# Trunk decoder on one core: x on another queue, folded memory squares, transposed last x, and a reordered layer border

## The chip, the cores and the metric

One core of one Trainium2 chip runs the whole program. The metric is device time in microseconds (us), the median of several executions. Engines are named by what they do: TensorE (PE in the rows; PEld is its weight load), VectorE (DVE), ScalarE (ACT), GpSimd (POOL) and SyncE (SP, which only issues transfers here).

## The reference, cut to what matters

The program computes a two-layer trunk over 256 positions of 1024 features.

```python
for l in range(DEPTH):                       # DEPTH = 2
    h = rmsnorm(x, ln_mix[l])
    ... = split(h @ w_in[l])                 # three token mixers and gates
    x = x + mixed @ w_out[l]
    x = x + memory_cross_attention(rmsnorm(x, ln_xq[l]), rmsnorm(mem, ln_xkv[l]), ...)
    x = x + peer_ffn(rmsnorm(x, ln_ffn[l]), ...)
return rmsnorm(x, ln_final)
```

`mem` holds 256 memory tokens; the squares for its norm do not depend on the layer. `peer_ffn` multiplies the normed tokens with a table of 16384 experts, applies gelu and gates, and multiplies with a second table. The kernel does this densely: 128 tiles "up" (expert table u) and 128 tiles "down" (expert table v).

## The kernel before

All weights arrive as a stream of 128x1024 tiles (512 KB each) in a ring of four slots. A "group" is four such tiles. ScalarE rounds a tile to its high part (`high_part`, L880), GpSimd or VectorE subtracts to get the low part (L413, L1394 `low_whole`, L1888 `low_part`), and TensorE multiplies with the three products high*high, high*low and low*high. Every engine has its own program, written out by hand, and runs it strictly in order; semaphores tie the programs together. `ev(name, n, per)` waits for a count that grows by `per` each layer, and `used(g, s)` waits until TensorE is through with slot s of group g.

The order of the work around the change is as follows.

- **Start.** SP issues the transfers of lb and smalls, of ring slot 0, the four parts of x, ring slot 1, three constants, and ring slots 2 and 3 (L331 to L345). VectorE waits for lb, makes a few tiny operations on it, ScalarE takes an Exp of it (L891) and a Sqrt on one column that only loads the Sqrt table (L892). Then ScalarE rounds slot 0 and, part by part, makes x times the gain (`unscaled_high`, L900) and its squares (L895). VectorE makes the low halves (L1399). TensorE runs 24 matmuls on zeros (L427) until the data come, then the first tile of the projection, then the sums of squares (`rms_pairs`, L446).
- **Memory squares, layer 0 only.** ScalarE squares `mem` (L1047). TensorE sums the squares over features and partitions with eight f32 matmuls against ones (`rms_sums`, L437) between the tiles of G_HI and G_HG. ScalarE takes the root (L1064). At the same place the window attention runs: VectorE `window_softmax` makes scores, two maxima and tiny operations on them (L1559 to L1566, the last of which sets `win_max`), ScalarE takes the exponentials (`window_exp`, L1029), VectorE normalises, TensorE turns the result (`window_turn`, L612). ScalarE must also free TensorE's two output banks (`evac`, L955; `evac_pair`, L984 and L986).
- **Last x.** Before the downs of each layer TensorE writes zeros into four banks (L836), into which all downs of the layer accumulate. In the last layer it adds x with sixteen f32 matmuls against the identity (L840), so that the final norm can be taken from the banks.
- **Downs.** The main part has 32 "up" tiles that alternate with 32 "down" tiles (`up_wide`, L791 and L792; `down`, L849). The tail has 96 downs. A down is 12 matmuls of 512 columns: for each half t of the tokens, three products, each for both halves of the columns. Its left operand is made by VectorE (`multiply`, L1914), ScalarE (`gated_high`, L1275) and VectorE (`gated_low`, L1920), one tile ahead.
- **Layer border.** After the tail ScalarE rounds slots 0 and 1 of the next layer, loads the Sqrt table (L1318), rounds slot 2, and copies three of the four banks (`y_out`, L1321). VectorE makes the low parts of slots 0 to 2, waits for the last down and copies the fourth bank (L1990). TensorE turns the rows back to features (L870), VectorE adds them to x (L1995), and the unscaled norm of the next layer begins as at the start.
- **End.** ScalarE squares and sums each half of the tokens (L1331), takes a root (L1334), VectorE inverts it (L1979) and scales the rows (L1982), SP stores them (L401).

## Time and profile before

| what | value |
|---|---|
| device time, median of 3 runs (lowest to highest) | 2448.22 us (2447.94 to 2448.79) |
| span of the profiled execution | 2446.1 us |
| what lies around the span | 2.1 us |
| TensorE busy | 2416.2 us, 99% |
| VectorE, ScalarE, GpSimd busy | 67%, 54%, 45% |

The span is counted from the first to the last instruction in the trace. TensorE is busy nearly always, so what counts are the few places in which it waits, and what is executed on TensorE itself.

### The profile page before, as it was taken

What the parts mean: (1) busy time and instruction counts of PE and PEld (TensorE: products, weight loads), DVE (VectorE), ACT (ScalarE), POOL (GpSimd) and SP (SyncE); (2) the same over time, 40 slices, a digit from 0 to 9 for tenths busy, and PEclk for the clock granted to TensorE, in tenths of its full rate; (3) what the DMA queues carried; (4) which work ended last, traced back from release to release, by engine and by line L of the source; (5) the groups of instructions that cost most, each with busy time, mean ns of one, the idle gap of its engine ahead of it and who ended that gap; (6) DMA issues with size and microseconds to landing.
All of it is one profiled execution on the core that took longest, in us unless ns stands there. A gap on an engine that the chain in (4) does not pass through costs nothing.

```text
span 2446.1 us, 44260 instructions
## 1 busy us (share of the span) xinstructions
PE 2416.2 (99%) x16080; PEld 2215.1 (91%) x16080; DVE 1637.6 (67%) x3205; ACT 1318.5 (54%) x2060; POOL 1097.9 (45%) x452
## 2 busy tenths in 40 slices
PE   9999999999999999999999999999999999999999
PEld 8999988999999888888889998889999998888887
DVE  7465734788995556777674557347799945567776
ACT  5575545555555555555554655555555545555454
POOL 5865776787774000000067657677877730000000
PEclk9999999999999999999999999999999999999999
DMA  6543454456767667777654435444566676677775
GB/s 231 172 134 118 170 190 144 158 180 200 258 235 250 211 206 225 247 243 241 207 186 157 139 131 170 164 164 156 186 213 242 239 248 204 204 226 243 247 241 170
DMA packets 186557, 486.13 MB, mean 199 GB/s; under 512 B 14272, under 2 KB 80832, under 8 KB 181824
## 3 DMA queue, kind: packets, MB, share of 16 engines
q1 hardware_dynamic: 179808, 443.26, 54.9%
q10 hardware_dynamic: 6624, 41.16, 4.9%
q8 instruction: 84, 1.38, 0.2%
q14 instruction: 41, 0.34, 0.1%
HBM read 449.76 MB, written 34.60 MB: 198 GB/s over the span
## 4 chain that ended last, share of the span: by engine, by line
PE 91%; DVE 5%; ACT 2%; issue 1%; DMA 0%; SPq 0%; DVEq 0%
PE banks L849 29%; PE banks L483 14%; PE banks L485 13%; PE banks L484 13%; PE banks L791 5%; PE banks L512 5%; PE banks L820 2%; PE banks L792 2%; PE banks L513 2%; PE banks L654 1%; DVE arena L1681 1%; PE banks L752 1%; ACT w_hi L880 1%; PE banks L736 1%; PE banks L717 1%
## 5 line engine op out<-in xcount | busy, mean ns | idle before, releaser
L413 POOL TENSOR_TENSOR w_lo<-ring,w_hi 128x1024 fp32r<-128x1024 f32 x448 | 1097.7, 2460 | 889.9 <-ACT w_hi L880 889.4
L880 ACT ACTIVATE w_hi<-ring 128x1024 fp32r<-128x1024 f32 x776 | 816.8, 1056 | 408.5 <-PE banks L849 338.7
L483 PE MATMUL banks<-h_r,w_hi 128*128 128x256 f32 x2448 | 696.9, 285 | 5.3 <-ACT arena L955 2.9
L485 PE MATMUL banks<-h_r,w_lo 128*128 128x256 f32 x2448 | 692.0, 283 | 0.0
L484 PE MATMUL banks<-h_r,w_hi 128*128 128x256 f32 x2448 | 691.8, 283 | 0.0
L849 PE MATMUL banks<-w_hi,o_r 128*128 128x512 f32 x2048 | 559.9, 390 | 0.0
L483 PEld LDWEIGHTS banks<-h_r,w_hi 128*128 128x128 f32 x2448 | 468.3, 191 | 7.8 <-issue 6.8
L484 PEld LDWEIGHTS banks<-h_r,w_hi 128*128 128x128 f32 x2448 | 468.5, 191 | 0.6 <-issue 0.5
L485 PEld LDWEIGHTS banks<-h_r,w_lo 128*128 128x128 f32 x2448 | 468.5, 191 | 0.0
L849 PEld LDWEIGHTS banks<-w_hi,o_r 128*128 128x128 f32 x2048 | 380.0, 188 | 79.4
L1888 DVE TENSOR_TENSOR w_lo<-ring,w_hi 128x1024 fp32r<-128x1024 f32 x320 | 389.7, 1218 | 31.4 <-ACT w_hi L880 31.4
L849 PE MATMUL banks<-w_lo,o_r 128*128 128x512 f32 x1024 | 316.8, 391 | 0.0
L849 PEld LDWEIGHTS banks<-w_lo,o_r 128*128 128x128 f32 x1024 | 192.2, 188 | 42.0
L1869 DVE SCALAR_TENSOR_TENSOR arena_r<-iota_f,arena,banks 128x256 fp32r<-128x256 f32 x512 | 211.0, 473 | 0.0
L1221 ACT ACTIVATE arena<-banks 128x256 f32<-128x256 f32 (+1 forms) x192 | 73.8, 385 | 248.7 <-PE banks L485 248.6
L1920 DVE TENSOR_TENSOR o_r<-arena,o_r 128x256 fp32r<-128x256 f32 x256 | 108.3, 423 | 138.7 <-ACT o_r L1275 138.7
L791 PE MATMUL banks<-h_r,w_hi 128*128 128x512 f32 x512 | 182.9, 397 | 0.0
L792 PE MATMUL banks<-h_r,w_lo 128*128 128x256 f32 x512 | 143.6, 280 | 0.0
L955 ACT ACTIVATE arena<-banks 128x256 f32<-128x256 f32 x114 | 43.7, 383 | 171.3 <-PE banks L485 171.3
L1934 DVE TENSOR_TENSOR banks<-banks,arena 128x256 f32<-128x256 f32 x64 | 27.6, 432 | 138.9 <-PE banks L849 138.9
L1914 DVE TENSOR_TENSOR arena<-arena,o_f 128x256 f32<-128x256 f32 x256 | 108.0, 422 | 18.4 <-DMA o_f<-gates_dram 8.8
L791 PEld LDWEIGHTS banks<-h_r,w_hi 128*128 128x128 f32 x512 | 96.2, 188 | 23.0
(301 smaller groups left out, 3465.4 us busy)
## 6 DMA issues: line engine op xcount, KB each, us to landing
ring<-in_stream SPq DMA_DIRECT2D x776, 512.0 KB, 3.4
gates_dram<-o_f ACTq DMA_DIRECT2D x32, 1024.0 KB, 5.5
o_f<-gates_dram SPq DMA_DIRECT2D x32, 1024.0 KB, 7.2
arena<-in_mem ACTq DMA_DIRECT2D x2, 1024.0 KB, 13.1
arena<-in_keys ACTq DMA_DIRECT2D x2, 1024.0 KB, 6.6
arena<-in_c_decay ACTq DMA_DIRECT2D x2, 768.0 KB, 5.7
x<-in_x SPq DMA_DIRECT2D x4, 256.0 KB, 5.7
out_dram<-arena SPq DMA_DIRECT2D x4, 256.0 KB, 2.1
```

The source lines that it names most:

```text
L413: pool.tensor_tensor(w_lo[:, s, :], ring[:, s, :], w_hi[:, s, :], ALU.subtract).then_inc(sem(f"low{s}"), 1)
L483: pe.matmul(out, lhs[0], rhs[0], start=first, stop=False)
L484: pe.matmul(out, lhs[0], rhs[1], start=False, stop=False)
L485: return pe.matmul(out, lhs[1], rhs[0], start=False, stop=last)
L512: pe.matmul(wide_out(s), hi, src[:, :, k, :], start=(k == 0), stop=False)
L791: pe.matmul(wide_out(parity), hi, h_r[:, :, k, :], start=(k == 0), stop=False)
L792: m = pe.matmul(tile_out(parity), lo, hr[0][:, k, :], start=False, stop=(k == KC - 1))
L849: m = pe.matmul(bank[:, 2 * t + half, :], gated_r[v][:, parity, t * P:(t + 1) * P], (w_hi, w_lo)[u][:, s, half * 512:(half + 1) * 512], st ...
L880: act.activation(w_hi[:, s, :], ring[:, s, :], ACT.Copy).then_inc(sem(f"high{s}"), 1)
L1869: ins = dve.scalar_tensor_tensor(one2[:, parity, t], bc(iota_f[:, :], 1, 2), col2[:, at], bank[:, bass.ds(i, 1), :].rearrange("p a (u v t) ...
L1888: dve.tensor_tensor(w_lo[:, s, :], ring[:, s, :], w_hi[:, s, :], ALU.subtract).then_inc(sem(f"low{s}"), 1)
L1920: dve.tensor_tensor(gated_r[1][:, parity, :], product, gated_r[0][:, parity, :], ALU.subtract).then_inc(sem("gated"), 1)
```

## The change

Six things are edited; the weights and what is computed stay the same.

1. The four transfers of x move from SP's queue to the head of ScalarE's program. On SP the first ring slot goes first, then smalls, then lb.
2. VectorE sums the squares of `mem` over the eight feature chunks (one reduction, into `rinv`); TensorE needs one matmul against ones instead of eight. The reduction stands behind the low part of the retention branch and ahead of `window_softmax`.
3. In the last layer x is brought into the banks by sixteen transposes that overwrite, instead of zeros and sixteen matmuls that add.
4. In every `down` the three products of one column half come one after the other. The last two downs of each layer are interleaved, so that the first half of the tokens is ready earlier; `down_three` tells that a third bank is ready.
5. ScalarE loads the Sqrt table after the last gelu of the main part, ahead of the tail, instead of at the border. At the border it rounds slot 0 earlier and slot 2 later; VectorE's low part of slot 2 goes to the end of the border.
6. At the end the second half of the tokens is squared bank by bank; VectorE scales the first sum and adds eps (`row_begun`) behind its scaling of the first half, and ScalarE's root takes that as its bias.

```diff
         @block.sync
-            sp.dma_start(lbp, a["lb"]).then_inc(sem("lb_loaded"), 16)
-            sp.dma_start(smalls[:, :, :], a["small"]).then_inc(sem("small_loaded"), 16)
...
             load(0, 0)
-            for k in range(0, KC, 2):
-                sp.dma_start(x[:, k:k + 2, :], a["x"][:, k:k + 2, :]).then_inc(sem(f"x{k}_loaded"), 16)
+            sp.dma_start(smalls[:, :, :], a["small"]).then_inc(sem("small_loaded"), 16)
+            sp.dma_start(lbp, a["lb"]).then_inc(sem("lb_loaded"), 16)
             load(0, 1)
...
         @block.tensor
                 if l == 0:
-                    rms_sums(square, KC, sem("mem_squared"), 1, bank[:, 6, 0:T]).then_inc(sem("mem_summed"), 1)
+                    pe.wait_ge(sem("mem_folded"), 1)
+                    pe.matmul(bank[:, 6, 0:T], ones[:, :], rinv[:, :], start=True, stop=True).then_inc(sem("mem_summed"), 1)
...
-                for b in range(4):
-                    pe.matmul(bank[:, b, :], zeros[:, :], bc(zeros[:, :], 1, 4), start=True, stop=True)
-                if l + 1 == DEPTH:
-                    for t in range(NT):
-                        for k in range(KC):
-                            pe.matmul(bank[:, 2 * t + k // 4, k % 4 * P:(k % 4 + 1) * P], x[:, k, t * P:(t + 1) * P],
-                                      ident[:, :], start=False, stop=True, skip_group_check=True)
-
-                def down(g, s, n, parity):
+                if l + 1 < DEPTH:
+                    for b in range(4):
+                        pe.matmul(bank[:, b, :], zeros[:, :], bc(zeros[:, :], 1, 4), start=True, stop=True)
+                else:
+                    for b in range(4):
+                        for q in range(4):
+                            pe.matmul(bank[:, b, q * P:(q + 1) * P], x[:, b % 2 * 4 + q, b // 2 * P:(b // 2 + 1) * P],
+                                      ident[:, :], start=(q == 0), stop=True, is_transpose=True, skip_group_check=True)
+
+                def down_ready(g, s, n):
                     wait_tile(g, s)
                     pe.wait_ge(sem("gated"), l * NK + n + 1)
+
+                def down_part(s, parity, t, half):
+                    for u, v in ((0, 0), (1, 0), (0, 1)):
+                        m = pe.matmul(bank[:, 2 * t + half, :], gated_r[v][:, parity, t * P:(t + 1) * P],
+                                      (w_hi, w_lo)[u][:, s, half * 512:(half + 1) * 512],
+                                      start=False, stop=True, skip_group_check=True)
+                    return m
+
+                def down(g, s, n, parity):
+                    down_ready(g, s, n)
                     for t in range(NT):
-                        for u, v in ((0, 0), (1, 0), (0, 1)):
-                            for half in range(2):
-                                m = pe.matmul(bank[:, 2 * t + half, :], gated_r[v][:, parity, t * P:(t + 1) * P],
-                                              (w_hi, w_lo)[u][:, s, half * 512:(half + 1) * 512],
-                                              start=False, stop=True, skip_group_check=True)
+                        down_part(s, parity, t, 0)
+                        m = down_part(s, parity, t, 1)
                         m.then_inc(sem(f"slot{s}_used") if t else sem("down_half"), 1)
+
+                def last_downs(g, s, n):
+                    down_ready(g, s, n)
+                    down_part(s, 0, 0, 0)
+                    down_part(s, 0, 0, 1).then_inc(sem("down_half"), 1)
+                    down_part(s, 0, 1, 0)
+                    down_ready(g, s + 1, n + 1)
+                    down_part(s + 1, 1, 0, 0)
+                    down_part(s + 1, 1, 0, 1).then_inc(sem("down_half"), 1)
+                    down_part(s, 0, 1, 1).then_inc(sem(f"slot{s}_used"), 1)
+                    down_part(s + 1, 1, 1, 0).then_inc(sem("down_three"), 1)
+                    down_part(s + 1, 1, 1, 1).then_inc(sem(f"slot{s + 1}_used"), 1)
...
         @block.scalar
+            for k in range(0, KC, 2):
+                act.dma_start(x[:, k:k + 2, :], a["x"][:, k:k + 2, :]).then_inc(sem(f"x{k}_loaded"), 16)
             act.sem_inc(sem("bank_free"), 2)
...
                 gelu_whole(NK - AHEAD - 1, 1)
+                act.activation(spare[:, :], eps[:, :], ACT.Sqrt)
 
                 def tail(i, last):
                     for s in range(SLOTS):
+                        if last and s == 2 and l + 1 < DEPTH:
+                            split_next(GROUPS - 1, 0)
...
                 if l + 1 < DEPTH:
-                    split_next(GROUPS - 1, 0)
                     split_next(GROUPS - 1, 1)
-                act.activation(spare[:, :], eps[:, :], ACT.Sqrt)
...
+                    ev("down_three")
+                    act.activation(square[:, 4:6, :].rearrange("p k t -> p (k t)"), bank[:, 2, :], ACT.Square,
+                                   accum_out=rsum[:, 1:2]).then_inc(sem("row_squared"), 1)
+                    for s in range(SLOTS):
+                        used(act, l * GROUPS + GROUPS - 1, s)
+                    act.activation(square[:, 6:8, :].rearrange("p k t -> p (k t)"), bank[:, 3, :], ACT.Square,
+                                   accum_out=rsum[:, 2:3]).then_inc(sem("row_squared"), 1)
+                    act.wait_ge(sem("row_squared"), 3)
+                    act.wait_ge(sem("row_begun"), 1)
+                    act.activation(mx[:, 1:2], rsum[:, 2:3], ACT.Sqrt, bias=mx[:, 2:3], scale=1.0 / D
+                                   ).then_inc(sem("row_rooted"), 1)
                     continue
-                split_next(GROUPS - 1, 2)
                 ev("down_half", NK, NK)
                 y_out(0, 0)
                 y_out(0, 1)
                 for s in range(SLOTS):
                     used(act, l * GROUPS + GROUPS - 1, s)
                 y_out(1, 1)
+                split_next(GROUPS - 1, 2)
...
         @block.vector
+                if l == 0:
+                    dve.wait_ge(sem("mem_squared"), 1)
+                    dve.tensor_reduce(rinv[:, :], square.rearrange("p k t -> p t k"), AX.X, ALU.add).then_inc(sem("mem_folded"), 1)
...
                     for t in range(NT):
+                        if t:
+                            dve.wait_ge(sem("row_squared"), 2)
+                            dve.tensor_scalar(mx[:, 2:3], rsum[:, 1:2], 1.0 / D, EPS, ALU.mult, ALU.add).then_inc(sem("row_begun"), 1)
                         dve.wait_ge(sem("row_rooted"), t + 1)
...
-                for s in range(SLOTS - 1):
+                for s in range(2):
                     low_whole(l * GROUPS + GROUPS, s)
-                for s in range(SLOTS):
-                    used(dve, l * GROUPS + GROUPS - 1, s)
+                ev("down_three")
                 dve.tensor_copy(y_rows[:, 1, 0:512], bank[:, 2, :]).then_inc(sem("y_out10"), 1)
...
                     fold_pair(l + 1, 2)
+                    low_whole(l * GROUPS + GROUPS, 2)
```

## Rows read from the trace of the kernel before

**Rows 1.** The page: busy us, share and instructions of each engine; granted clock by slice.

```profile
PE 2416.2 (99%) x16080; PEld 2215.1 (91%) x16080; DVE 1637.6 (67%) x3205; ACT 1318.5 (54%) x2060; POOL 1097.9 (45%) x452
PEclk9999999999999999999999999999999999999999
```

**Rows 2.** Timeline of the start: begin and length in us, engine, line, operation, [idle <-releaser].

```profile
1.18 7.99 PE L427 MATMUL banks<-zeros 128*128 128x512 bf16 x24 [1.18 <-DVE ones L1367]
2.14 1.86 SPq L340 DMA_DIRECT2D x<-in_x  x4
2.40 0.17 DVE L1372 COPY low<-arena 128x4 f32<-128x4 f32 x1 [1.28 <-DMA arena<-in_lb]
5.26 1.06 ACT L880 ACTIVATE w_hi<-ring 128x1024 fp32r<-128x1024 f32 x1 [0.29 <-DMA ring<-in_stream]
8.31 0.91 ACT L900 ACTIVATE o_r<-x,smalls 128x256 fp32r<-128x256 f32 x2 [0.69 <-DMA x<-in_x]
```

**Rows 3.** The view of DMA issues: count, KB each, median us from issue to landing.

```profile
arena<-in_lb SPq DMA_DIRECT2D x1, 4.0 KB, 1.6
freq<-in_c_freq SPq DMA_DIRECT2D x1, 1.0 KB, 5.5
```

**Rows 4.** Timeline around the memory squares in layer 0, all engines.

```profile
125.85 0.17 DVE L1566 TENSOR_SCALAR negm<-mx 128x8 f32<-128x8 f32 x1
126.60 4.77 POOL L413 TENSOR_TENSOR w_lo<-ring,w_hi 128x1024 fp32r<-128x1024 f32 x2 [5.95 <-ACT w_hi L880]
128.78 0.40 ACT L1029 ACTIVATE arena<-arena,negm 128x128 f32<-128x128 f32 x1
130.75 3.61 PE L437 MATMUL banks<-arena,ones 128*128 128x256 f32 x16
142.74 0.36 PE L483 MATMUL banks<-h_r,w_hi 128*128 128x256 f32 x1 [1.33 <-ACT arena L955]
```

**Rows 5.** A reduction by line (total, mean ns), then timelines of VectorE beside GpSimd.

```profile
L1851 DVE TENSOR_REDUCE arena<-arena 128x128 f32<-128x2048 f32 x8 | 18.3, 2286 | 0.3
...
166.51 2.72 DVE L1573 TENSOR_TENSOR arena<-arena,rsum 128x512 f32<-128x512 f32 x1
166.28 5.22 POOL L413 TENSOR_TENSOR w_lo<-ring,w_hi 128x1024 fp32r<-128x1024 f32 x2 [0.66 <-ACT w_hi L880]
...
1373.57 1.49 DVE L1564 TENSOR_TENSOR mx<-mx,small 128x8 f32<-128x8 f32 x1
```

**Rows 6.** Timeline of TensorE where x is added in layer 1.

```profile
1995.58 1.04 PE L836 MATMUL banks<-zeros 128*128 128x512 bf16 x4
1996.46 3.73 PE L840 MATMUL banks<-ident,x 128*128 128x128 f32 x32
...
2000.38 0.40 PE L791 MATMUL banks<-h_r,w_hi 128*128 128x512 f32 x1
2002.81 0.62 PE L849 MATMUL banks<-w_hi,o_r 128*128 128x512 f32 x2
```

**Rows 7.** Timeline of the layer border, ScalarE and TensorE.

```profile
1218.36 1.28 ACT L1318 ACT_TABLE_LOAD   x1
...
1220.35 0.61 PE L849 MATMUL banks<-w_hi,o_r 128*128 128x512 f32 x2
1222.72 1.09 PE L870 MATMUL banks<-ident,arena 128*128 128x128 f32 x8 [0.22 <-DVE arena L1990]
```

**Rows 8.** Timeline of the tail's first downs in layer 0, three engines.

```profile
961.11 0.41 ACT L1275 ACTIVATE o_r<-arena 128x256 fp32r<-128x256 f32 x1
961.55 0.42 DVE L1920 TENSOR_TENSOR o_r<-arena,o_r 128x256 fp32r<-128x256 f32 x1 [0.91 <-ACT o_r L1275]
961.95 1.07 PE L849 MATMUL banks<-w_hi,o_r 128*128 128x512 f32 x4
963.31 1.07 PE L849 MATMUL banks<-w_hi,o_r 128*128 128x512 f32 x4
```

**Rows 9.** Timeline of VectorE at the end of the program.

```profile
2440.65 1.41 DVE L1982 SCALAR_TENSOR_TENSOR arena<-banks,mx,arena 128x512 f32<-128x512 f32 x2
```

More of the change, by code:

```diff
@@ L859, in _ @@
                 settle()
-                with pe.Fori(0, N_TAIL) as i:
+                with pe.Fori(0, N_TAIL - 1) as i:
                     for s in range(SLOTS):
                         down(G_TAIL + i, s, NK - AHEAD + i * SLOTS + s, s % 2)
+                for s in range(2):
+                    down(GROUPS - 1, s, NK - SLOTS + s, s % 2)
+                last_downs(GROUPS - 1, 2, NK - 2)
                 if l + 1 < DEPTH:
@@ L1985, in _ @@
                 link(dve.tensor_copy(small[:, :], smalls[:, l + 1, :]))
-                for s in range(SLOTS - 1):
+                for s in range(2):
                     low_whole(l * GROUPS + GROUPS, s)
-                for s in range(SLOTS):
-                    used(dve, l * GROUPS + GROUPS - 1, s)
+                ev("down_three")
                 dve.tensor_copy(y_rows[:, 1, 0:512], bank[:, 2, :]).then_inc(sem("y_out10"), 1)
```

16 lines of the change are left out of this document (6 added, 10 removed).

## The prediction

> **What bounds the kernel now.** First the page: TensorE is busy for 2416.2 of 2446.1 us, the other engines far less, at the upper clock level (2.4 GHz) in every slice [rows 1]. So an edit counts only if it shortens TensorE's own work where it never waits, or moves a wait that TensorE really has. Next the timelines of TensorE, read for waits: the ones near the edits are the start (it runs on zeros until 9 us because the data are not there [rows 2]), 1.33 us at 142.74 in layer 0, released by ScalarE [rows 4], and the layer border [rows 7]. Last, for each edit, the timelines of ScalarE, VectorE and GpSimd at that place, to see whose work arrives just in time.
>
> A profiled execution has a span of 2446.1 us; the median is 2448.22, so 2.1 us lie around the span and are added back at the end. A run of this kernel can tell about 0.2%, 4.9 us, from no change.
>
> **Start.** Before, ScalarE's second pair of x parts starts at 8.31, released by a transfer; from there its chain to TensorE runs on without transfers [rows 2]. The change takes 1.86 us of issuing off SP and puts it ahead of ScalarE's first work [rows 2]; that work waits for lb anyway, so the issues themselves cost nothing. But lb is now behind ring slot 0 on its queue, and everything on ScalarE is behind lb in program order. Before, lb lands at 2.40, 1.6 us after its issue [rows 2, 3], so it was issued at 0.8; third in line it goes out two issues of 0.47 later, at 1.7. Nothing shows its landing there. One bound is 1.6 again (3.3), the other the small constant that went out behind a ring slot and x, 5.5 [rows 3] (7.2). I take the middle, 3.55 (5.3), since it has one ring slot ahead of it and x on the other queue beside it. From lb's landing to ScalarE being ready for the ring slot took 5.26 - 0.29 - 2.40 = 2.57 us (Exp, the load of the Sqrt table, a Sqrt) [rows 2]. So it is ready at 7.85; rounding (1.06) and the first pair (0.91), each overlapping the next by 0.1, put the second pair at 9.6 instead of 8.31: **+1.3**, bounds -0.7 and +3.2. That x itself lands earlier is hidden behind this.
>
> **Memory squares.** Sixteen passes take 3.61 us of TensorE [rows 4]; two remain, 0.45, so 3.2 us of work go. It is worth nothing: TensorE's next wait, at 142.74, is for ScalarE to free a bank, and ScalarE runs without a gap from its exponentials at 128.78 until there [rows 4]. The saved time becomes a longer wait, and a gain is excluded because ScalarE's work is not shortened. What is added is a reduction of 2048 elements on VectorE ahead of `window_softmax`: 2.29 us by the nearest reduction of that size [rows 5], whose stride differs. TensorE's wait for it is covered (it ends near 124, TensorE arrives at 130.75). Behind it VectorE's tiny operations L1564 to L1566 are queued, whose last one releases the exponentials. It would end at 125.85 + 0.17 + 2.29 = 128.3, just ahead of 128.78. But from 126.60 GpSimd runs two subtractions for 4.77 us [rows 4], and VectorE operations with two SBUF inputs are held up by these: in layer 1 the 8-element L1564 took 1.49 us, and L1573 took 2.72 us beside a GpSimd pair that itself stretched to 5.22 [rows 5], as if they took turns. L1564 now starts at 127.7, inside the first subtraction (to 129.0), and L1565 inside the second (to 131.5); L1566 ends at 131.8. The exponentials start **3.0** us later, and ScalarE hands that on to TensorE. Bounds: 0 (nothing is held) and 5.4 (one more GpSimd operation of 2.4 comes between).
>
> **Last x.** The zeros take 0.88 (from 1995.58 to 1996.46) and 32 passes 3.73 us [rows 6]. Sixteen transposes remain. Half the passes at the same rate would be 1.87; eight transposes at the border take 1.09 [rows 7], so sixteen at most 2.18. The saving is between 2.43 and 2.75; I take **-2.6**, all on the path: TensorE has no wait here, and in layer 0, which has only the zeros, the same engines keep up.
>
> **Order inside a down.** 256 downs keep their matmuls, but three in a row now go to one bank. In the tail six take 963.31 - 961.95 = 1.36 us, 0.2267 each, with banks alternating [rows 8]. In `up_wide` all sixteen go to one bank: seven pairs of 512 and 256 columns take 2.43 us [rows 6], 0.347 a pair. With a fixed cost c per matmul and r per column, 512r + c = 0.2267 and 768r + 2c = 0.347 give 1/r = 2.41 columns per ns, the upper clock level itself, so nothing is left over for the bank. I take 0; the rounding of the rows allows 0.4 ns for each of 3072, plus or minus 1.2 us.
>
> **Sqrt table ahead of the tail.** A load takes 1.28 us [rows 7], the small Sqrt about 0.2. They now stand between the last gelu and `gated_high`, which VectorE's `gated_low` and then TensorE wait for. Before, `gated_high` starts at 961.11 and `gated_low` ends at 961.97; the down that needs it starts at 961.95 + 2 x 0.2267 = 962.40 [rows 8]: 0.43 us of cover. 1.5 us later makes 963.5, so TensorE stands for 1.15 us, once; afterwards ScalarE has more idle than work per tile and the lead is rebuilt. The rows of layer 1 repeat this pattern: **+2.3** for both. Bounds 0 (the load runs ahead during the idle) and 3.0 (no cover). The Trainium skill (ScalarE: Activation LUTs, What ACT_TABLE_LOAD costs) puts a change of table at 1.28 us and a drain of 1.38 behind it. The trace shows the load and no drain; by that page each stall would be 1.38 longer.
>
> **Border.** The load leaves, slot 2 moves back, and the copies of the banks start while TensorE still multiplies. Before, the second eight transposes start at 1222.72, held by VectorE's copy [rows 7]. The last matmul ends at 1220.96 [rows 7], its successor starts somewhat ahead of that; the third bank is ready three matmuls (0.68) before the end, VectorE's copy of 0.7 is then done at 1221.0, and eight transposes of at most 1.09 lead to 1221.8. Everything to the next layer's first sums hangs on it: **-0.9**, bounds -1.3 (all the waits there) and 0. The early part of the last downs needs its last left operand 0.7 us sooner; it is 0.45 ahead by then.
>
> **End.** The first half is ready three matmuls earlier, 0.68 us. But VectorE makes `row_begun` behind its two scalings of that half (1.41 us [rows 9]), and ScalarE's second root waits for `row_begun`. From the scalings' end it is one tiny operation, a root of 0.3 and an inverse of 0.2, about 0.7, where before inverse alone stood there: 0.7 saved, 0.7 spent, **0**; bounds -0.5 and +0.3.
>
> **Sum.** +1.3 + 3.0 - 2.6 + 0 + 2.3 - 0.9 + 0 = +3.1: span 2449.2, time **2451.3**, +0.13%, no difference by the bound.
>
> **Rivals.**
> (a) VectorE's tiny operations slip between GpSimd's: the fold costs 0. Against it speak the 1.49 and 2.72 us. 2448.3.
> (b) lb passes the ring slot and the start gains 0.7: 2449.3. Its 1.6 us speaks for it, the constant's 5.5 against.
> (c) Slower: TensorE's clock falls in layer 0. With the fold it stands idle from 131.2 until the exponentials are over and a bank is freed, some 4.5 us, and again before 145.8, some 2.8; the longest wait before is 1.4. The granted clock shows no fall anywhere [rows 1], but the 24 zero matmuls at the start took 7.99 us [rows 2], 0.333 each, against 1.04/4 = 0.26 for the same shape later [rows 6]: an engine out of idleness lost 1.75 us over them. Two such returns make +3.5: 2454.8. It decides if the granted clock falls from 2.4 to 1.2 GHz after either wait; ScalarE's own lateness may hide the first. The Trainium skill (TensorE: Matmul & The Clock Gate, Why this matters for your kernels) warns of such gaps; no stretch of this trace shows one.
> (d) The drain of the table load is real: 2 x 1.38, 2454.1; the rows show no such gap.
> (e) No new wait bites: start -0.7, fold 0, tail 0, x -2.6, border -0.9 make -4.2: 2444.0. It needs three readings to fail at once.
>
> **How the numbers follow.** Forecast 0.51, (a) 0.15, (b) 0.13, (c) 0.10, (d) 0.05, (e) 0.06. The range is 2447.4 to 2454.4: it holds the forecast with most of its bounds, (a), (b), (d) and a single fall of the clock, and leaves out (e) and the double fall. Faster means under 2443.3: only beyond (e), 0.02. Slower means over 2453.1: (c), (d) and 0.03 of the forecast's upper bounds, 0.18. The same: 0.80.
>
> **What would show it.** Start: lb landing near 5.3, the second pair of x parts near 9.6. Fold: L1564 and L1565 stretched beside GpSimd, exponentials near 133 (with the start's shift), TensorE waiting some us ahead of the first and third G_HG tile. Tail: a table load ahead of the first `gated_high` and a wait of 1.15 us at the second down, in both layers. Last x: sixteen transposes in 1.7 to 2.2 us. Border: no wait between the last down and the transposes. End: the second root released by VectorE. The forecast is wrong if the downs' pitch differs from 0.2267, or if the table load or the reduction lies in time that I read as needed and is not.

## The result, and the profile after

The changed kernel takes 2453.99 us (median of 13 runs, 2452.47 to 2455.51) against 2447.98 for the kernel before in the same comparison (13 runs, 2446.9 to 2449.72): 6.0 us more, a ratio of 1.0023 [1.0016, 1.0031]. The profiled execution has a span of 2451.7 us, 5.6 more than before. So the change is slower: the median lies 0.9 us beyond the 2453.1 from which the prediction says slower (the interval reaches to either side of that bound), near the upper end of its range and 2.7 us above its forecast.

The page of the changed kernel (busy us, share and instructions; its granted clock is 0.9 or more in every slice, as in [rows 1]):

```profile
PE 2413.7 (98%) x16046; PEld 2213.0 (90%) x16046; DVE 1643.7 (67%) x3207; ACT 1319.0 (54%) x2062; POOL 1098.1 (45%) x452
```

TensorE has 34 instructions and 2.5 us of busy time less than in [rows 1], and the program is 5.6 us longer: it stands still for about 8 us more. The averages don't say where. The timelines do, at the places that the change touches.

**Start.** Timeline of the changed kernel, all engines (begin and length in us, engine, line, operation, [idle before <- releaser]):

```profile
1.67 0.42 SPq L337 DMA_DIRECT2D arena<-in_lb  x1
7.05 0.17 DVE L1403 COPY low<-arena 128x4 f32<-128x4 f32 x1 [5.93 <-DMA arena<-in_lb]
10.47 1.29 ACT L924 ACTIVATE o_r<-x,smalls 128x256 fp32r<-128x256 f32 x3
12.53 0.36 PE L480 MATMUL banks<-o_r,w_hi 128*128 128x256 f32 x1 [3.21 <-DVE o_r L1430]
16.96 3.69 PE L443 MATMUL banks<-arena,ones 128*128 128x256 f32 x16
20.30 0.47 PE L480 MATMUL banks<-o_r,w_hi 128*128 128x256 f32 x1
```

lb is issued at 1.67 and used at 7.05 (at 2.40 in [rows 2]). The third of the three x copies at 10.47, which opens the second pair, begins at 11.27 in the trace; in [rows 2] it is 8.31: 3.0 us later. TensorE stands still for 3.21 us ahead of its first tile. In the trace of the kernel before, the second tile of the projection is this line:

```profile
16.23 0.47 PE L483 MATMUL banks<-o_r,w_hi 128*128 128x256 f32 x1
```

Then comes a second loss, seen in the changed kernel's table by stretches (length, busy time of each engine in the order PE, PEld, DVE, ACT, POOL, then the granted clock, the DMA share and GB/s):

```profile
14.00:17.00 3.00, 3.00 (x16) 3.00 (x16) 1.95 (x4) 3.00 (x7) 0.00 (x0) 0.50 0.52 196
```

From 14 to 17 us TensorE runs at 0.50 of its upper level, that is at 1.2 GHz, though it has work all the time. The second tile starts at 20.30 instead of 16.23, 4.07 later. The slices of the page are 61 us wide and hide this.

**Memory squares.** Timeline of the changed kernel around the fold:

```profile
121.76 1.90 ACT L1071 ACTIVATE arena<-arena 128x2048 f32<-128x2048 f32 x1
125.78 3.83 DVE L1580 TENSOR_REDUCE rinv<-arena 128x256 f32<-128x2048 f32 x1
130.70 4.75 POOL L410 TENSOR_TENSOR w_lo<-ring,w_hi 128x1024 fp32r<-128x1024 f32 x2 [5.95 <-ACT w_hi L902]
133.29 2.18 DVE L1598 TENSOR_TENSOR mx<-mx,small 128x8 f32<-128x8 f32 x1
135.50 0.17 DVE L1599 TENSOR_TENSOR esink<-small,mx 128x8 f32<-128x8 f32 x1
135.91 0.40 ACT L1053 ACTIVATE arena<-arena,negm 128x128 f32<-128x128 f32 x1 [3.04 <-DVE negm L1600]
140.03 0.55 PE L480 MATMUL banks<-h_r,w_hi 128*128 128x256 f32 x1 [4.59 <-ACT arena L1008]
149.87 0.35 PE L480 MATMUL banks<-h_r,w_hi 128*128 128x256 f32 x1 [1.07 <-ACT arena L979]
```

ScalarE makes the squares in 1.90 us, and the reduction takes 3.83. An operation on eight elements, L1598, takes 2.18 us and ends at 135.47, where GpSimd's pair ends too (130.70 + 4.75 = 135.45). ScalarE's exponentials wait 3.04 us for it, TensorE 4.59 us for ScalarE. The third G_HG tile starts at 149.87, 7.13 later than in [rows 4]; 4.08 of it comes from the start, so the fold costs 3.05.

**Tail, layer border, last x, end.** Timeline of the changed kernel, first at the tail of layer 0:

```profile
968.14 1.28 ACT L1328 ACT_TABLE_LOAD   x1
969.43 0.20 ACT L1328 ACTIVATE eps<-eps 128x1 f32<-128x1 f32 x1
969.54 0.40 ACT L1299 ACTIVATE o_r<-arena 128x256 fp32r<-128x256 f32 x1
969.09 0.39 PE L848 MATMUL banks<-w_hi,o_r 128*128 128x512 f32 x1
970.45 0.50 PE L848 MATMUL banks<-w_hi,o_r 128*128 128x512 f32 x1 [0.98 <-DVE o_r L1954]
```

The border:

```profile
1228.76 0.39 PE L848 MATMUL banks<-w_hi,o_r 128*128 128x512 f32 x1
1228.99 1.91 PE L892 MATMUL banks<-ident,arena 128*128 128x128 f32 x16
1232.17 0.36 PE L480 MATMUL banks<-o_r,w_hi 128*128 128x256 f32 x1 [1.28 <-DVE o_r L1430]
```

The last x:

```profile
2002.83 1.91 PE L839 MATMUL banks<-ident,x 128*128 128x128 f32 x16
2004.49 0.47 PE L789 MATMUL banks<-h_r,w_hi 128*128 128x512 f32 x1
```

The end:

```profile
2445.66 0.39 PE L848 MATMUL banks<-w_hi,o_r 128*128 128x512 f32 x1
2447.35 0.29 ACT L1365 ACTIVATE mx<-rsum,mx 128x1 f32<-128x1 f32 x1 [0.50 <-DVE mx L2014]
2447.88 1.41 DVE L2019 SCALAR_TENSOR_TENSOR arena<-banks,mx,arena 128x512 f32<-128x512 f32 x2
```

And from the timeline of the kernel before, at the border, the last x and the end:

```profile
1225.09 0.36 PE L483 MATMUL banks<-o_r,w_hi 128*128 128x256 f32 x1 [1.28 <-DVE o_r L1399]
1999.95 0.47 PE L791 MATMUL banks<-h_r,w_hi 128*128 128x512 f32 x1
2439.61 0.61 PE L849 MATMUL banks<-w_hi,o_r 128*128 128x512 f32 x2
2442.16 1.41 DVE L1982 SCALAR_TENSOR_TENSOR arena<-banks,mx,arena 128x512 f32<-128x512 f32 x2
```

The table load stands ahead of the high part (969.54), and a down that should follow the last one by 0.23 follows it by 970.45 - 969.09 = 1.36: 1.13 us of standstill, and the same in layer 1. At the border the sixteen transposes run without a wait, where [rows 7] shows one. From the end of the last down to the next tile it is 1232.17 - 1229.15 = 3.02 us, where it was 1225.09 - 1220.96 = 4.13 [rows 7]. The last x takes 2004.49 - 2002.83 = 1.66 us, where zeros [rows 6] and products took 1999.95 - 1995.58 = 4.37 until the next tile (L791): 2.71 less. At the end the second root waits 0.50 us for VectorE; from the end of the last matmul to the last scalings it is 2447.88 - 2446.05 = 1.83 us, where it was 2442.16 - 2440.22 = 1.94.

### The profile page after: what moved, and what is told of

The parts are those of the page before. It is cut to its first block, busy times and chain, and to the rows that moved or that the text cites. A ratio compares the mean times of both kernels' runs of the same rounds, so it can differ in the third digit from the quotient of the medians.

```text
span 2451.7 us, 44189 instructions
## 1 busy us (share of the span) xinstructions
PE 2413.7 (98%) x16046; PEld 2213.0 (90%) x16046; DVE 1643.7 (67%) x3207; ACT 1319.0 (54%) x2062; POOL 1098.1 (45%) x452
## 3 DMA queue, kind: packets, MB, share of 16 engines
q8 instruction: 84, 1.38, 0.2%
## 4 chain that ended last, share of the span: by engine, by line
PE 91%; DVE 6%; ACT 2%; issue 1%; DMA 0%; DVEq 0%; SPq 0%; ACTq 0%
PE banks L848 28%; PE banks L480 13%; PE banks L482 13%; PE banks L481 13%; PE banks L789 5%; PE banks L509 5%; PE banks L818 2%; PE banks L790 2%; PE banks L510 2%; PE banks L652 1%; DVE arena L1715 1%; PE banks L750 1%; ACT w_hi L902 1%; PE banks L734 1%; PE banks L715 1%
## 5 line engine op out<-in xcount | busy, mean ns | idle before, releaser
L848 PE MATMUL banks<-w_hi,o_r 128*128 128x512 f32 x2048 | 644.8, 391 | 2.0 <-DVE o_r L1954 2.0
L848 PE MATMUL banks<-w_lo,o_r 128*128 128x512 f32 x1024 | 398.8, 389 | 0.0
```

The costliest lines, as they stand in the source:

```text
L848: m = pe.matmul(bank[:, 2 * t + half, :], gated_r[v][:, parity, t * P:(t + 1) * P], (w_hi, w_lo)[u][:, s, half * 512:(half + 1) * 512], st ...
```

## The experiments

The intervals of the medians (about 2 us either way) are as wide as most single steps, so each step is read from the traces: from the time at which the same table load on ScalarE starts, in each kernel, less that in the changed kernel. 69 us lies behind the start, 146 and 160 around the end of the fold's stretch, 1271 behind the tail and the border of layer 0, 1641 ahead of the last x. The span closes the row. All times in us; the ratio is to the kernel before, which was measured anew beside each group of runs (medians 2447.98 to 2448.49).

| kernel | 69 | 146 | 160 | 269 | 425 | 1271 | 1641 | span | median | ratio [95%] |
|---|---|---|---|---|---|---|---|---|---|---|
| before | -4.09 | -7.13 | -7.13 | -7.15 | -6.90 | -7.08 | -7.05 | 2446.1 | 2447.98 | 1 |
| changed | 0 | 0 | 0 | 0 | 0 | 0 | 0 | 2451.7 | 2453.99 | 1.0023 [1.0016, 1.0031] |
| u_start | -3.98 | -3.98 | -3.96 | -3.95 | -3.65 | -3.05 | -3.06 | 2448.7 | 2450.48 | 1.0007 [0.9998, 1.0016] |
| lb_first | -4.32 | -4.31 | -4.30 | -4.32 | -4.06 | -4.01 | -3.94 | 2447.8 | 2449.62 | 1.0005 [0.9996, 1.0014] |
| warm36 | -1.07 | -1.08 | -1.08 | -1.07 | -1.05 | -1.05 | -0.47 | 2451.3 | 2453.22 | 1.0020 [1.0011, 1.0029] |
| u_fold | +0.71 | -2.32 | -2.32 | -2.33 | -2.02 | -2.02 | -2.07 | 2449.7 | 2451.27 | 1.0010 [1.0001, 1.0019] |
| red_contig | -0.30 | -0.31 | -0.30 | -0.30 | -0.29 | -0.28 | -1.26 | 2450.5 | 2453.84 | 1.0022 [1.0013, 1.0031] |
| red_late | +0.91 | -2.13 | -0.63 | -0.64 | +0.48 | +0.50 | -0.01 | 2451.7 | 2452.21 | 1.0014 [1.0005, 1.0023] |
| red_fill | +0.59 | -2.44 | -2.44 | -2.47 | -2.21 | -2.18 | -2.99 | 2448.8 | 2451.19 | 1.0012 [1.0003, 1.0021] |
| t_late | -0.39 | -0.39 | -0.39 | -0.39 | +0.61 | -0.66 | -1.40 | 2449.1 | 2451.57 | 1.0012 [1.0003, 1.0021] |
| u_border | +0.01 | 0.00 | +0.01 | -0.02 | +1.07 | +2.19 | +2.74 | 2454.5 | 2455.39 | 1.0029 [1.0018, 1.0039] |
| u_x | -0.21 | -0.21 | -0.21 | -0.22 | +0.04 | +0.33 | +0.03 | 2454.5 | 2456.47 | 1.0031 [1.0020, 1.0043] |
| u_down | +0.69 | +0.68 | +0.69 | +0.66 | +1.66 | +1.66 | +0.91 | 2452.7 | 2454.37 | 1.0025 [1.0016, 1.0035] |
| best | -3.98 | -7.02 | -7.02 | -7.04 | -6.03 | -7.31 | -7.35 | 2442.7 | 2444.51 | 0.9985 [0.9976, 0.9994] |

Two things vary from run to run and belong to no edit. Kernels with the same start differ by -0.4 to +0.9 at 69 us. The four late ones are u_fold, red_late, red_fill and u_down: in their traces TensorE stands still for 4.15 to 4.47 us ahead of its first tile, as its zeros end sooner, and the granted clock stays low for longer (in u_fold 0.50 from 11 to 17 us, where the changed kernel has 0.95 from 11 to 14 and 0.50 from 14 to 17). And between 269 and 425, and 1271 and 1641, steps of up to 1.1 us come and go where these kernels execute the same; in u_start one of 0.60, in u_x one of 0.29 lies between 425 and 1271. A part of these is the clock as well: in warm36, red_late, u_border and u_x it falls near 1357 us (in warm36 0.51 from 1355 to 1358, in the changed kernel 1.00), and 0.5 us are lost there. The reason for the rest is open.

### The start put back: u_start

```
 sync:   lb, smalls, load(0, 0), x[0:2] .. x[6:8], load(0, 1)   # was: load(0, 0), smalls, lb, load(0, 1)
 scalar: (no x)                                                # was: x[0:2] .. x[6:8]
```

> The changed kernel with its start put back (SyncE issues lb, smalls, the ring slot, then x; ScalarE issues no x), all else changed. Theory: in the trace of the changed kernel the second tile of layer 0 starts at 20.30 us against 16.23 before, +4.07, of which 3.0 is lb landing late (VectorE's first copy of low at 7.05, ScalarE's first x copies behind the exponential) and 1.06 the lower TensorE clock (granted 0.50 from 14 to 17 us) after the engine had stood still for 3.21 us. With the old order the second tile is back at 16.2, the clock of that stretch is near full, and the median falls from 2453.99 by 4.07 to 2449.9. Rival 1: the clock falls there whatever the order; then 3.0 come back and the median is 2451.0. Rival 2: what is late at the start is caught up behind it (a later wait swallows it); then the second tile is back but the median falls by under 1 us, 2453.0 or more.

It is 3.98 earlier at 69 us, stays so through the fold, and the median falls by 3.5. The granted clock is 1.00 in the whole stretch from 12 to 20 us. The theory holds, and both rivals fail: the clock does not fall here, and no wait further on swallows the late start. From 269 to 1641 us 0.9 goes again, in the steps without an edit that are named above.

### lb first, x still on ScalarE's queue: lb_first

```
 sync:   lb, load(0, 0), smalls, load(0, 1)
```

> The changed kernel with x still issued by ScalarE, but lb as SyncE's first load, ahead of ring slot 0. It parts two reasons for lb's late landing (5.4 us after its issue; 1.6 in the kernel before). Theory: lb's few packets wait behind slot 0's on SyncE's queue; issued first it lands at about 2.4 us, the exponential is out of the way before slot 0 lands, the first x copies of ScalarE stand at 7.4 to 8.3 us as before, the second tile starts at 15.7 to 16.4 us, and the median is 2449.4 to 2450.2. Rival: it is x on the second queue, 1 MB at the same time, that slows every load at the start; then lb still lands at 4 us or later, or x and slot 0 land late instead, less than 2 of the 4.07 us come back, and the median is 2452 or more.

Timeline of lb_first:

```profile
0.75 0.39 SPq L335 DMA_DIRECT2D arena<-in_lb  x1
3.71 0.17 DVE L1403 COPY low<-arena 128x4 f32<-128x4 f32 x1 [2.59 <-DMA arena<-in_lb]
```

The whole 4 us come back with one line. But lb is used at 3.71, not at 2.4: it takes 2.9 us to land, against 1.6 as first in line with x behind it on the same queue [rows 3], and 5.4 as third. So 2.5 of the delay are its place behind ring slot 0 and smalls. The other 1.3 come either from the x beside it on the other queue or from slot 0, which goes out 0.5 us sooner behind it than in the kernel before; no run parts these two. The Trainium skill (DMA: Bandwidth & Descriptors, Issuing engines are not separate DMA queues) says that loads issued by different engines run on the same DMA engines and interleave; if x is the reason, the 2.9 beside the 1.6 agrees. x on another queue itself gains 0.2 to 0.3 us at most (-4.32 against -4.09 and -3.98).

### More zeros for TensorE at the start: warm36

```
-            for n in range(24):
+            for n in range(36):
                 pe.matmul(bank[:, 1, :], zeros[:, :], bc(zeros[:, :], 1, 4), start=True, stop=True)
```

> The changed kernel with 36 instead of 24 matmuls of zeros on TensorE ahead of its first wait, so that it works until about 11.9 us and stands still for 0.6 instead of 3.2 us. Theory: the lower granted clock from 14 to 17 us follows from that standstill and costs 1.06 us: the granted clock stays at 0.9 or more there, the second tile starts 12.53 + 6.7 = 19.2 us or so after the start instead of 20.30, and the median falls to about 2452.9. Rival 1: the clock falls because of the many matmuls and DMAs at that time: 0.5 stays, time unchanged at 2454.0 or later by up to 1 us where the zeros end behind the first tile's inputs. Rival 2: what TensorE gains there the next wait takes (ScalarE's squares or splits): the clock is up, the second tile early, the median unchanged.

Timeline, then the stretch from 14 to 17 us, of warm36:

```profile
12.60 0.35 PE L480 MATMUL banks<-o_r,w_hi 128*128 128x256 f32 x1 [0.73 <-DVE o_r L1430]
15.97 3.62 PE L443 MATMUL banks<-arena,ones 128*128 128x256 f32 x16
```

```profile
14.00:17.00 3.00, 3.00 (x20) 2.70 (x19) 1.95 (x5) 3.00 (x7) 0.00 (x0) 1.00 0.54 204
```

The first tile starts no earlier (12.60), but with 0.73 instead of 3.21 us of standstill ahead of it the clock stays at 2.4 GHz and the sums start at 15.97 instead of 16.96. 1.07 us are gained and kept for 1200 us. The theory holds: the clock did not fall for the many matmuls and transfers (rival 1), and no later wait took the gain (rival 2). So of the start's 4.07, 3.0 are lb and 1.07 the clock behind TensorE's standstill. The Trainium skill (TensorE: Matmul & The Clock Gate, Why this matters for your kernels) warns of gaps in TensorE's work for this reason; these two rows agree with it.

### The fold undone: u_fold

```
-                    pe.wait_ge(sem("mem_folded"), 1)
-                    pe.matmul(bank[:, 6, 0:T], ones[:, :], rinv[:, :], start=True, stop=True).then_inc(sem("mem_summed"), 1)
+                    rms_sums(square, KC, sem("mem_squared"), 1, bank[:, 6, 0:T]).then_inc(sem("mem_summed"), 1)
-                    dve.tensor_reduce(rinv[:, :], square..., AX.X, ALU.add).then_inc(sem("mem_folded"), 1)
```

> The changed kernel with 16 matmuls for the memory's squares again and no reduction on VectorE. Theory: the reduction stands ahead of the window's maxima on VectorE, ScalarE's exponentials wait for these, and TensorE's next tiles for ScalarE; the 3.1 us that TensorE saves only lengthen its wait. The first tile of HG starts without the 4.59 us wait, no stretch there at the lower clock, the third tile of HG is 3.06 earlier against its surroundings, and the median falls from 2453.99 to 2450.9. Rival: the saved matmuls are worth their 3.1 us, the late exponentials cost 6 and the two cancel only in part; with the matmuls back under 0.5 us of the shift goes: 2453.5 or more.

From 69 to 146 us the row goes from +0.71 to -2.32: 3.03 are gained by giving TensorE 3.1 us more to do. The theory holds, its rival fails.

### The reduction reads without a stride: red_contig

```
-    act.activation(square, mem, ACT.Square)                       # [k t]
+    act.activation(square as [t k], mem, ACT.Square)              # and the reduction reads [t k]
```

> The changed kernel with the memory's squares written by ScalarE token by token, so that VectorE's reduction reads them in their order and not with a stride of 256. Theory: the reduction takes 2.29 us (as the other reductions of this size) instead of 3.83, VectorE reaches the small operations 1.54 us earlier, at 131.75, but in the middle of GpSimd's two low parts (130.70 to 135.45), and while GpSimd's pair runs a small operation waits for the end of the running one (1.49, 2.18 and 2.72 us in rows of both kernels), one small operation for each: the exponentials start at 135.4 to 136.0 as now, and the median stays at 2453.5 to 2454.5. Rival 1: the small operations slip in: the exponentials start at 134.4, the median falls by 1.5 to 2452.5. Rival 2: the stride isn't the reason for 3.83 and nothing changes on VectorE. The strided write may cost ScalarE time; it is idle there for 3 us.

Timeline of red_contig:

```profile
121.45 4.12 ACT L1071 ACTIVATE arena<-arena 128x2048 f32<-128x2048 f32 x1
127.60 2.28 DVE L1580 TENSOR_REDUCE rinv<-arena 128x256 f32<-128x2048 f32 x1
130.39 4.75 POOL L410 TENSOR_TENSOR w_lo<-ring,w_hi 128x1024 fp32r<-128x1024 f32 x2 [5.95 <-ACT w_hi L902]
133.55 1.61 DVE L1598 TENSOR_TENSOR mx<-mx,small 128x8 f32<-128x8 f32 x1
```

The stride is the reason for 3.83: without it the reduction takes 2.28. But the strided write costs ScalarE 4.12 instead of 1.90 us, so VectorE gets to L1598 no earlier, and the run can't part the theory from rival 1. What it does show a second time: L1598, which starts later against the pair here, is let go when GpSimd's second subtraction ends all the same (130.39 + 4.75 = 135.14; 133.55 + 1.61 = 135.16).

### The reduction behind the maxima: red_late, and with zeros in place of the saved work: red_fill

```
 red_late, window_softmax(0):
     dve.tensor_scalar(negm...).then_inc(sem("win_max"), 1)
+    dve.wait_ge(sem("mem_squared"), 1)
+    dve.tensor_reduce(rinv[:, :], square..., AX.X, ALU.add).then_inc(sem("mem_folded"), 1)
 red_fill, the same and on TensorE:
+    for n in range(28):
+        pe.matmul(bank[:, 6, 0:T], zeros[:, :], bc(zeros[:, :], 1, 2), start=True, stop=True)
     pe.wait_ge(sem("mem_folded"), 1)
```

> The changed kernel with the reduction behind the window's maxima on VectorE, where it waits for ScalarE's exponentials for 3.8 us anyway. Theory: the fold's whole price of 3.06 is its place ahead of the maxima; here the exponentials start as early as in the kernel before against their surroundings (VectorE done with the maxima 3.8 to 4.5 us earlier), and the 3.1 us that TensorE saves are not on the path (its next tiles wait for ScalarE), so the median falls to 2450.9, the same as without the fold. Rival 1: now TensorE's 3.1 us count too, 2448 to 2449.5. Rival 2: the reduction delays the probabilities behind the exponentials or TensorE's one matmul for the sums, and one half or more of the 3.06 stays: 2452.4 or more.

> The kernel with the late reduction (the one whose reduction stands behind the window's maxima), and on TensorE 28 matmuls of zeros, 128x256, some 3.0 us, ahead of the one matmul for the memory's sums: the work that the fold took off TensorE, put back as work without use. In the run without them the fold's place gave back 3.03 us by 146 us, but 1.50 were lost again by 159 us, in a stretch in which the granted clock fell to 0.59 behind waits of 1.56 and 2.56 us. Theory: TensorE's idleness itself costs the 1.50, since the clock falls behind it; with the zeros the clock stays at 0.95 or more from 148 to 152, the table load at 159.7 in the changed kernel comes 3.0 earlier (start set equal), and the median is 2450.9. Rival 1: the loss comes from the late reduction on VectorE (it holds something behind it): 1.5 stay lost, 2452.4. Rival 2: the zeros delay the next tile: 2452.4 or more, with a full clock.

In red_late the place alone gives 3.04 back (+0.91 at 69, -2.13 at 146), as expected. By 160 us, however, 1.50 are lost again, by a way that none of its theories had. Its timeline and its stretch from 148 to 152:

```profile
137.90 0.36 PE L480 MATMUL banks<-h_r,w_hi 128*128 128x256 f32 x1 [1.56 <-ACT arena L1008]
147.74 0.42 PE L480 MATMUL banks<-h_r,w_hi 128*128 128x256 f32 x1 [2.56 <-ACT arena L979]
```

```profile
148.00:152.00 4.00, 4.00 (x23) 4.00 (x23) 3.93 (x3) 1.76 (x3) 3.38 (x2) 0.59 0.00 0
```

And red_fill:

```profile
135.43 3.23 PE L631 MATMUL banks<-zeros 128*128 128x256 bf16 x28
147.42 0.36 PE L480 MATMUL banks<-h_r,w_hi 128*128 128x256 f32 x1 [1.29 <-ACT arena L981]
```

```profile
148.00:152.00 4.00, 4.00 (x36) 4.00 (x35) 3.93 (x3) 2.78 (x5) 3.69 (x2) 1.00 0.00 0
```

With work without use in place of the work saved, the wait ahead of the third tile is 1.29 instead of 2.56, the clock stays at 1.00, 36 matmuls fit where 23 did, and the 1.50 are not lost (-2.44 at 146 and at 160). So the work that the fold saves on TensorE is worth nothing in this stretch, and its absence can cost 1.5 us: TensorE stands still and comes back at the lower clock. This is read from one execution of each; that of red_late took 2453.55, its median is 2452.21, so not every execution need lose as much. In the changed kernel the clock falls too (0.57 from 140 to 144), but ScalarE is so late there that TensorE still waits behind it (1.07 at 149.87): no kernel with the early reduction loses anything from 146 to 160.

### The table load behind the tail's last high part: t_late

```
                 gelu_whole(NK - AHEAD - 1, 1)
-                act.activation(spare[:, :], eps[:, :], ACT.Sqrt)
 ...
                             gated_high(NK - AHEAD + i * SLOTS + s + 1, (s + 1) % 2)
+                        if last and s == 2:
+                            act.activation(spare[:, :], eps[:, :], ACT.Sqrt)
```

> The changed kernel with the square root's table load moved from ahead of the tail to behind the last high part of the tail's last group, in both layers; ScalarE's order at the border is kept otherwise. Theory: the load of 1.28 us ahead of the tail keeps the high part of gated back and TensorE waits 0.98 us for it in each layer (L848 at 970.45 and 2187.35); behind the last high part ScalarE is idle for some 2.5 us, so the load hides: median 2453.99 - 1.96 = 2452.0. Rival 1: at the layer border it delays the split of the next weights by 1.3 us, so the border's 0.97 is lost: one layer's gain is taken back, 2453.0. Rival 2: the waits at the tail's start come from another engine (VectorE's product) and stay: 2454.0.

From 425 to 1271 the row goes from +0.61 to -0.66: 1.27 in one layer, border kept. From 1641 (-1.40) to the end of the span (-2.6) it is 1.2. Timeline of t_late, ScalarE:

```profile
1223.97 1.28 ACT L1336 ACT_TABLE_LOAD   x1
1225.37 1.04 ACT L902 ACTIVATE w_hi<-ring 128x1024 fp32r<-128x1024 f32 x1
1226.48 1.09 ACT L1347 ACTIVATE arena<-banks 128x512 f32<-128x512 f32 x2
```

The load lies in time in which ScalarE would wait: in the changed kernel the halves of y start 1.57 us behind the last split and here right behind it. The theory holds, and neither rival does.

### ScalarE's old order at the border: u_border

```
-    in the tail's last group, ahead of the last high part: split_next(GROUPS - 1, 0)
+    behind the tail: split_next(GROUPS - 1, 0)
-    behind y_out(1, 1): split_next(GROUPS - 1, 2);  VectorE: low_whole(.., 2) last
+    ahead of y_out(0, 0): split_next(GROUPS - 1, 2);  VectorE: low_whole(.., 2) ahead of its half of y
```

> The changed kernel with ScalarE's order at the layer border put back (all splits of the next weights behind the tail and ahead of the halves of y, and VectorE's third low part ahead of its own half of y), the table load still ahead of the tail. It parts two reasons for the 0.97 us that the border gained. Theory: the order brings the gain, since the halves of y no longer stand behind the third split: the border is 0.7 to 1.0 us longer, 2454.7 to 2455.0. Rival: the table load of 1.28 us, which left the border for the tail, brings it; then the old order loses 0.3 or less: 2454.0 to 2454.3.

From 425 to 1271 the row goes from +1.07 to +2.19. Timeline of u_border:

```profile
1228.95 1.06 ACT L902 ACTIVATE w_hi<-ring 128x1024 fp32r<-128x1024 f32 x1 [1.31 <-PE banks L848]
1229.88 0.39 PE L848 MATMUL banks<-w_hi,o_r 128*128 128x512 f32 x1
1230.63 1.06 PE L892 MATMUL banks<-ident,arena 128*128 128x128 f32 x8 [0.36 <-ACT arena L1345]
1231.92 1.09 PE L892 MATMUL banks<-ident,arena 128*128 128x128 f32 x8 [0.23 <-DVE arena L2025]
1234.29 0.36 PE L480 MATMUL banks<-o_r,w_hi 128*128 128x256 f32 x1 [1.28 <-DVE o_r L1429]
```

From the end of the last down to the next tile it is 1234.29 - 1230.27 = 4.02 us, against 3.02 in the changed kernel and 4.13 before. So of the 1.1 that the border gained the order brings 1.0, and all else, the load that left it included, 0.1: the theory holds, the rival fails. The row's step is 0.1 larger than the 1.0; behind this border the granted clock falls (0.50 from 1236 to 1239 us), which it doesn't in the changed kernel. ScalarE's third split waits 1.31 us for its slot, with its parts of y queued behind it; eight transposes wait for these, and the other eight for VectorE's part of y, which stands behind its third low part. The run put both orders back together and doesn't part the two.

### The last x, and the order of a down: u_x and u_down

```
 u_x:    layer 1: 4 matmuls of zeros and 16 products with ident that add (32 passes), in place of 16 transposes
 u_down: for u, v in ((0, 0), (1, 0), (0, 1)): for half in range(2): matmul    # all downs but the last two
```

> The changed kernel with the last x brought in as before: 4 matmuls of zeros and 16 products with the identity at 0.23 us that add. Theory: they stand on TensorE's path with nothing beside them, 4.37 us against 1.66 for the 16 transposes alone: the median rises by 2.4 to 2.7, to 2456.4 to 2456.7. Rival: the shift of 7.1 to 4.7 us that the changed kernel shows ahead of the last stage has another cause (a ScalarE wait behind it that is longer in one and shorter in the other); the median rises by under 1 us: 2454.0 to 2455.0.

> The changed kernel with the down products of all tiles but the last two in their old order (the two halves of the features in turn for each pair of parts, so that each part of gated is used twice running), the last two as changed. Theory: the matmul's pitch is 0.227 us in both orders in the traces, the weight load is hidden in both, and the time doesn't change: 2453.5 to 2454.5. Rival: the old order is better or worse by what a hidden load shows at the tile's border, up to 1.2 us either way (64 tiles in each layer by up to 0.01 us): 2452.8 or 2455.2.

u_x has +0.03 at 1641 and +2.76 at the table load ahead of layer 1's tail, at 2185 us: 2.7, all of it kept to the end. u_down goes from +1.66 at 425 to +1.66 at 1271, over all the downs of layer 0: 0.00. Both theories hold.

### What the runs point to: best

lb_first, u_fold and t_late together, and at the end:

```
                         for half in range(2):
                             dve.scalar_tensor_tensor(y_rows[:, t, cols], ...)
+                            if t == 0 and half == 0:
+                                dve.wait_ge(sem("row_squared"), 2)
+                                dve.tensor_scalar(mx[:, 2:3], rsum[:, 1:2], ...).then_inc(sem("row_begun"), 1)
```

> What the runs so far point to: lb as SyncE's first load (x stays on ScalarE's queue), no fold (16 matmuls for the memory's squares), the square root's table load behind the last high part of the tail, the last x by transposes and the new order at the layer border kept; besides, at the end, VectorE makes the first half of the second row's sum (row_begun) between the two scalings of the first row, not behind both. By the steps measured against the changed kernel: start -3.9 to -4.3, fold -3.0, tail -2 x 1.13 to -2 x 1.27, end -0.2 to -0.4 (the last root waits 0.50 us for it now): 2453.99 - 9.9 = 2444.1 (2443.6 to 2444.8), which is 0.17% below the kernel before. Rival: the gains don't add, since a wait that one leaves open another covers (the tail's load at the border against the border's own order): 2446 or more, within 0.1% of the kernel before.

2444.51 us, 0.9985 [0.9976, 0.9994]: faster than both, than the kernel before by 0.15%. The gains add, against the rival. Timeline of its end:

```profile
2437.04 0.39 PE L847 MATMUL banks<-w_hi,o_r 128*128 128x512 f32 x1
2438.27 0.29 ACT L1365 ACTIVATE mx<-rsum,mx 128x1 f32<-128x1 f32 x1
2438.79 1.41 DVE L2013 SCALAR_TENSOR_TENSOR arena<-banks,mx,arena 128x512 f32<-128x512 f32 x2
```

From the end of the last matmul to the last scalings it is 2438.79 - 2437.43 = 1.36 us, in the changed kernel 1.83, and the 0.50 of the root's wait are gone.

## Why the prediction came out as it did

The measured time is in the range, but not at the forecast, and it falls on slower, to which the prediction gave a chance of 0.18 against 0.80 for no difference. Step by step, forecast against trace:

| step | predicted (bounds) | shown | by |
|---|---|---|---|
| start | +1.3 (-0.7 to +3.2) | +4.0 to +4.1 | before and u_start at 69 us; second tile, +4.07 |
| memory squares | +3.0 (0 to 5.4) | +3.03 | u_fold; before, 69 to 146 us |
| last x | -2.6 (-2.75 to -2.43) | -2.7 | u_x |
| order inside a down | 0 (-1.2 to +1.2) | 0.00 | u_down |
| table load, two tails | +2.3 (0 to 3.0) | +2.5 | t_late, 1.27 and 1.2 |
| border | -0.9 (-1.3 to 0) | -1.1 | last down to next tile, 4.13 to 3.02; u_border, 1.0 of it |
| end | 0 (-0.5 to +0.3) | -0.1 | last matmul to last scalings, 1.94 to 1.83 |
| sum | +3.1 | +5.7 | span +5.6, median +6.0 |

**The start** is the step that was wrong, beyond its own upper bound, and it carries the miss: 2.8 of the start against 2.6 of the sum. The mechanism was right (lb behind slot 0, ScalarE behind lb). Of the two landings that the rows bounded, 1.6 and 5.5 us, the prediction took the middle; the constant's 5.5, a small load behind large ones on this very queue, was the nearer row, and lb took 5.4. That is 1.7 of the 2.8 missing. The other 1.07 is the clock: the prediction followed ScalarE's lateness to TensorE, but didn't ask what TensorE does in the 3.2 us that it then stands still, although it had read in the zero matmuls [rows 2] that this engine comes out of idleness slowly. Rival (c) had the mechanism, and put it only at the fold.

**The fold** came out at the predicted size, by the predicted mechanism: the reduction pushes VectorE's small operations beside GpSimd's pair, and the exponentials start when that pair is through. That the size fits so well is in part luck, for two terms were off. The reduction took 3.83, not 2.29, for its stride, which the prediction named and didn't price. And one small operation was held, L1598 for 2.18 us, where the prediction had two, one for each subtraction; L1599 behind it took 0.17. Both ways end with the pair. Whether a reduction of 2.29 us would have led there too isn't shown, as red_contig was late for another reason. Rival (a) is refuted by L1598's 2.18 us and by the 3.03 of u_fold. The prediction's sentence that TensorE's saved work is worth nothing holds; red_late and red_fill add that it can be worth less than nothing.

**Rival (c)**: the clock does fall behind the wait at the fold (0.57), and as the prediction allowed, ScalarE's lateness hides it there. **Rival (b)**: lb doesn't pass slot 0. **Rival (d)**: no drain shows; the operation ahead of the load ends 0.02 us before it in the trace, and the next one starts 0.01 us behind it (968.14 + 1.28, then 969.43). The Trainium skill (ScalarE: Activation LUTs, What ACT_TABLE_LOAD costs) adds a drain of 1.38 us to each load; with it the next operation would start at 970.8, an estimate from that figure. The trace doesn't agree. **Rival (e)**: every one of the waits that it left out was there.

**Tail, border, x, downs, end** went as their steps said, within 0.2 us each. The cover of 0.43 us, counted from three rows [rows 8], was the right way to price the load: that ScalarE is only 54% busy over the whole span was no cover at that place.

## What to carry to other kernels

Work taken off the busiest engine is worth something only where that engine doesn't wait next; put the replacement where its own engine idles, and ask what stands in line behind it there. A small load on which an engine's first instruction hangs goes out first on its queue. Where an edit makes TensorE stand still, price the slower clock behind the standstill as well as the standstill itself, and look for it in stretches of a few us, since the slices of the page hide it.

## What the runs showed of the hardware that was not expected

- Behind a standstill of 3.21 us TensorE ran 3 us at a granted 0.50; with 0.73 us it stayed at 1.00. In red_late it ran at 0.59 from 148 to 152 us, behind waits of 1.56 and 2.56 us that lie ten us apart; in red_fill, with a wait of 1.29 alone, at 1.00.
- A VectorE reduction over 2048 elements took 3.83 us with a stride of 256 elements and 2.28 without; ScalarE's write of the same 2048 took 1.90 without and 4.12 with a stride.
- A VectorE operation on eight elements with two inputs ended within 0.03 us of GpSimd's running subtraction in all nine kernels with the early reduction (135.47 and 135.45 in the changed one, 135.16 and 135.14 in red_contig). In layer 1 of the kernel before it was so beside a single subtraction too: 1373.57 + 1.49 [rows 5], where the subtraction ends at 1375.03.
- The matmuls of one stretch differ from run to run: from 290 to 364 us the 128 of L509 on h_r take 395 ns each in the changed kernel and 399 in t_late, in which nothing of that stretch is changed. What the reason is stays open.
